# Hybrid decoder step: merge-gate tiles before the up-projections, kept in DRAM, and the first up-projection from halves

## The edit

All 72 gate jobs (24 tiles of 3 pieces) become a stage of their own, GP, ahead of all 72 up jobs, stage U. A gate job's tanh goes from ScalarE to one of four small buffers and a GpSimd DMA stores it in DRAM; the up's eviction reads the gate back from a ring of three row tiles (128 x 1088). The first branch's up job becomes 12 products of halves like the others. The three gate-path tensors (az, gz, mz) are stored and loaded again, split in halves. The 24 gates of the first branch fill the memory stage. The split of the output weights moves into stage U, and the halves of the merged sum get a buffer of their own.

```diff
-    pairs = lambda br: [(k, br, f, c) for f in range(KD) for c in range(3) for k in ("gate", "up")]
+    tiles = lambda kind, some: [(kind, t // KD, t % KD, c) for t in some for c in range(3)]
...
-    add("PA", pairs(0))
-    add("PB", pairs(1))
-    add("PM", pairs(2))
+    add("GP", tiles("gate", range(G0)))
+    add("U", tiles("up", range(3 * KD)))
...
-    return [STAGE["PA"][k + x]] if x < 2 - s % 2 else []
+    return [STAGE["GP"][k + x]] if x < 2 - s % 2 else []
...
+            def keep_gate(n):
+                _, br, f, c = JOBS[n]
+                c0, cw = CH[c]
+                m = GJ.index(n)
+                hv_wait_free(pool, n)
+                pool.dma_start(gates_kept[KD * br + f, :, c0:c0 + cw], gate_out[m % 4][:, 0:cw]).then_inc(gate_kept[m % 4], 16)
...
+            def load_gates(t):
+                n = job("up", t // KD, t % KD, 0)
+                if t >= 3:
+                    hv_wait_free(sp, n - 7)
+                sp.dma_start(gate_in[t % 3], gates_kept[t]).then_inc(gate_rows_in[t % 3], 16)
+            sp.wait_ge(az_out, 16)
+            sp.wait_ge(mz_out, 16 * (PT + 1))
+            sp.dma_start(Z[0][2], az_kept).then_inc(z_in[0], 16)
+            load_slot(U0)
+            load_slot(U0 + 1)
+            for i in range(4):
+                sp.wait_ge(gate_kept[i], 16 * len(GJ) // 4)
+            for t in range(3):
+                load_gates(t)
+            hv_wait_full(sp, GJ[-1])
+            sp.wait_ge(gz_out, 16 * (PT + 1))
+            sp.dma_start(Z[1][2], gz_kept).then_inc(z_in[1], 16)
+            for t in range(3, 3 * KD):
+                load_slot(U0 + t - 1)
+                load_gates(t)
+                if t == 4:
+                    sp.dma_start(Z[2][2], mz_kept).then_inc(z_in[0], 16)
+                if t == KD + 2:
+                    hv_wait_full(sp, job("up", 0, KD - 1, 2))
+                    load_set("o0", w_o[0, :, 0:W].rearrange("(k p) n -> p k n", p=P))
+                if t == 2 * KD + 2:
+                    hv_wait_full(sp, job("up", 1, KD - 1, 2))
+                    load_set("o1", w_o[0, :, W:2 * W].rearrange("(k p) n -> p k n", p=P))
...
-                elif kind == 0:
-                    i = LOAD_OF["pair", 0, f]
-                    pe.wait_ge(ring_in[i % 2], slot_count(i))
+                else:
+                    i = LOAD_OF["up", kind, f]
+                    w_hi, w_lo, _ = ring_of(i)
+                    pe.wait_ge(ring_split, i + 1)
                     if f == 0 and c == 0:
-                        pe.wait_ge(tr_free, TRN["tail", TS + 1] + 1)
-                    for k in range(KW):
-                        end = nc.tensor.matmul(bank[:, 0:cw], RA_up[i % 2][:, k, :], azT[:, k, t],
-                                               start=(k == 0), stop=(k == KW - 1))
...
+                        pe.wait_ge(z_split, KW * (kind + 1))
+                    b_hi, b_lo, _ = Z[kind]
                     end = split_product(bank[:, 0:cw], [(w_hi[:, k, :], w_lo[:, k, :], b_hi[:, k, t], b_lo[:, k, t])
                                                         for k in range(KW)])
...
+                        nc.scalar.activation(gate_out[m % 4][:, 0:cw], bank[:, 0:cw], ACT.Tanh, scale=0.5)\
+                            .then_inc(hv_free[n % 2], 1)
...
                     hv_wait_full(dve, n)
-                    hv_wait_free(dve, n - 1)
-                    m = ZJ.index(n - 1)
+                    dve.wait_ge(gate_rows_in[t % 3], 16 * (t // 3 + 1))
...
-                    nc.vector.scalar_tensor_tensor(out=out, in0=tanh[m % 2][:, 0:cw], scalar=1.0,
+                    nc.vector.scalar_tensor_tensor(out=out, in0=gate_in[t % 3][:, c0:c0 + cw], scalar=1.0,
                                                    in1=bank[:, 0:cw], op0=ALU.add, op1=ALU.mult).then_inc(hv_free[n % 2], 1)
...
+            for n in STAGE["U"]:
                 heavy(n)
...
+                if c == 1 and br == 0 and 3 <= f < 7:
+                    gate_path_low(1, f - 3)
+                if c == 1 and br == 1 and f < KW:
+                    gate_path_low(2, f)
+                if c == 1 and br == 1 and f >= 4:
+                    set_low("o0", f - 4)
+                if c == 1 and br == 2 and 3 <= f < 7:
+                    set_low("o1", f - 3)
+            for r in range(3):
+                merged_low(r)
```

More of the change, by code:

```diff
@@ L121 @@
 KJ = [n for n in NJ if JOBS[n][1] in ("k", "mk")]
-ZJ = [n for n, j in enumerate(JOBS) if j[0] == "gate" or (j[0] == "cols" and j[1] in ("az", "gz", "mz"))]
+ZJ = [n for n, j in enumerate(JOBS) if j[0] == "cols" and j[1] in ("az", "gz", "mz")]
+GJ = list(STAGE["GP"])
+SET_IN = {"mk": (4, 16), "mv": (5, 16), "q": (0, 32), "k": (1, 32), "gv": (2, 32), "mq": (3, 32), "mq2": (4, 32),
+          "o0": (5, 32), "o1": (0, 48)}
 SETS = ["v", "mk", "mv", "q", "k", "gv", "mq", "o0", "o1"]
 PLACES = {"v": (30720, 34816), "mk": (21760, 43008), "mv": (30720, 38912), "q": (43008, 34816),
-          "k": (30720, 38912), "gv": (39424, 21760), "mq": (26112, 46592), "o0": (45568, 35072),
-          "o1": (21760, 30720)}
+          "k": (30720, 38912), "gv": (39424, 21760), "mq": (26112, 46592), "o0": (17408, 21760),
+          "o1": (0, 4352)}
 def ring_loads():
@@ L136, in ring_loads @@
         elif j[0] in ("gate", "up"):
-            key = ("pair", j[1], j[2])
+            key = (j[0], j[1], j[2])
         else:
@@ L146 @@
 LOAD_OF = {key: i for i, (key, _) in enumerate(LOADS)}
-MZ0, PA0, PB0 = LOAD_OF["mz", 0], LOAD_OF["pair", 0, 0], LOAD_OF["pair", 1, 0]
+MZ0, PA0, U0 = LOAD_OF["mz", 0], LOAD_OF["gate", 0, 0], LOAD_OF["up", 0, 0]
 def next_load(n):
@@ L154, in next_load @@
         i = LOAD_OF[j[1], j[2]] + 1
-    elif j[0] == "up" and j[3] == 0:
-        i = LOAD_OF["pair", j[1], j[2]] + 1
+    elif j[0] in ("gate", "up") and j[3] == 1:
+        i = LOAD_OF[j[0], j[1], j[2]] + 1
     else:
         return None
-    return i if i < len(LOADS) and i not in (MZ0, PA0) else None
+    return i if i < len(LOADS) and i not in (MZ0, PA0, U0) else None
 NU = H * PT
@@ L344, in hybrid_step @@
         kTsM, PsM, aTsM = at(48640, [H, NMEM]), at(49664, [NMEM]), at(49920, [2, P])
-        kpageM = [at(35072 + 1024 * i, [2, W]) for i in range(2)]
-        vpageM = [at(37120 + 1024 * i, [2, W]) for i in range(2)]
+        kpageM = [at(26112 + 1024 * i, [2, W]) for i in range(2)]
+        vpageM = [at(28160 + 1024 * i, [2, W]) for i in range(2)]
         RC = [trio(f"rc{i}", 46592 + 2048 * i, 47616 + 2048 * i, [KD, P]) for i in range(2)]
-        RA = [trio(f"ra{i}", 39424 + 2560 * i, 40448 + 2560 * i, [KD, P]) for i in range(2)]
@@ L351, in hybrid_step @@
[L351 to L359, removed]
@@ L360, in hybrid_step @@
-        m_first = part("m_first_hi", 39424, [KD, P]), part("m_first_lo", 40448, [KD, P])
-        x_res, y_row = [at(42496 + 512 * i, [W]) for i in range(2)], [at(43520 + 512 * i, [W]) for i in range(2)]
+        mzT = at(21760, [KW, T])
+        RG = [trio(f"rg{i}", 39424 + 2048 * i, 40448 + 2048 * i, [KD, P]) for i in range(2)]
+        gate_out = [at(35072 + CHW * i, [CHW]) for i in range(4)]
+        Z = [trio("az", 17408, 21760, [KW, T]), trio("gz", 4352, 0, [KW, T]), trio("mz", 13056, 8704, [KW, T])]
@@ L363, in merged @@
+        merged_parts = [trio(f"merged{x}", 0, off, [4, T])[1:] for x, off in enumerate((26112, 30720))]
+        m_hi = part("merged_hi", 35072, [KD, T + NS_TOK])
+        RU = [trio(f"ru{i}", 44288 + 1024 * i, 44800 + 1024 * i, [KW, P]) for i in range(2)]
+        gate_in = [at(46336 + T * i, [T]) for i in range(3)]
+        tmp = [at(49600 + CHW * i, [CHW]) for i in range(2)]
+        x_res, y_row = [at(50328 + 512 * i, [W]) for i in range(2)], [at(8704 + 512 * i, [W]) for i in range(2)]
         def merged(f):
-            return merged_parts[f // 4][:, f % 4, :]
+            return merged_parts[f // 4][1][:, f % 4, :]
@@ L397, in hybrid_step @@
         ring_high, ring_split = sem("ring_high"), sem("ring_split")
-        wv_in = [sem(f"wv_in{c}") for c in range(4)]
-        w_set_in = {k: sem(f"w_{k}_in") for k in SETS[1:]}
-        mqb_in = sem("w_mq_second_in")
+        w_in_done = [sem(f"weights_in{c}") for c in range(6)]
         w4_high, w4_split = sem("w4_high"), sem("w4_split")
@@ L410, in hybrid_step @@
         rows_out = [sem("rows_out0"), sem("rows_out1")]
-        out_done, mv_out, mk_out, gz_out = sem("out_done"), sem("mv_out"), sem("mk_out"), sem("gz_out")
+        out_done, mv_out, mk_out = sem("out_done"), sem("mv_out"), sem("mk_out")
+        az_out, gz_out, mz_out = sem("az_out"), sem("gz_out"), sem("mz_out")
+        gate_kept = [sem(f"gate_kept{i}") for i in range(4)]
+        gate_rows_in = [sem(f"gate_rows_in{i}") for i in range(3)]
         tanh_done = sem("tanh_done")
@@ L442, in hybrid_step, with set_wait_in @@
         low_rows, rows_added = sem("low_rows"), sem("rows_added")
+        def set_wait_in(eng, kind):
+            x, count = SET_IN[kind]
+            eng.wait_ge(w_in_done[x], count)
         def map_of(u, c):
```

(186 more changed lines are left out.)

88 lines of the change are left out of this document (46 added, 42 removed).

## The program it belongs to

```python
proj = h @ w_in
(aq, ak, av, az, gq, gk, gv, gz, gr, mq, mz, gl) = jnp.split(proj, ...)
ua = (oa.reshape(B, T, A_WIDTH) * jax.nn.silu(az)) @ w_branch[0]     # differential attention
ub = (ob.reshape(B, T, G_WIDTH) * jax.nn.silu(gz)) @ w_branch[1]     # gated linear attention
um = (om.reshape(B, T, M_WIDTH) * jax.nn.silu(mz)) @ w_branch[2]     # cross-attention to memory
g_a, g_b, g_m = jnp.split(gl, N_BRANCH, axis=-1)
merged = jax.nn.sigmoid(g_a) * ua + jax.nn.sigmoid(g_b) * ub + jax.nn.sigmoid(g_m) * um
y = x + merged @ w_o
```

## Baseline

| what | us |
|---|---|
| median of 3 runs (1322.85 to 1326.15) | 1323.62 |
| profiled execution, its span | 1323.9 |
| PE busy | 1274.8 (96%), 7790 matmuls |
| weight loads of PE | 1110.3 (84%) |
| VectorE, ScalarE, GpSimd busy | 556.2, 455.2, 130.6 |
| DMA | 94.45 MB, mean 71 GB/s |
| chain that ended last | PE 88%, DVE 5%, ACT 3%, issue 2%, DMA 1% |

### One profiled run, no edit

How to read it: one execution, slowest core, us unless ns; L and a number is a source line. 1 busy time by engine, 2 the same in 40 slices (tenths; PEclk the granted TensorE clock), 3 DMA queues, 4 the chain that set the end, 5 groups by cost and what they waited for, 6 DMA issues and landing times.

```text
span 1323.9 us, 19380 instructions
## 1 busy us (share of the span) xinstructions
PE 1274.8 (96%) x7790; PEld 1110.3 (84%) x7790; DVE 556.2 (42%) x1213; ACT 455.2 (34%) x1023; POOL 130.6 (10%) x222
## 2 busy tenths in 40 slices
PE   6999999999899999999999999999999999999997
PEld 5788889887578877798777887788999999999886
DVE  5663335656863225368733443222132222222511
ACT  5553224545753244356523332212122111212200
POOL 0000000011120000000110000000122212222100
PEclk9999999999999999999899999999999999999999
DMA  8432111110015410011213204331111131110432
GB/s 269 145 112 88 41 48 44 33 33 17 1 45 163 160 52 17 16 40 61 69 49 99 85 1 134 112 110 48 49 40 32 48 112 49 48 49 6 155 102 71
DMA packets 89929, 94.45 MB, mean 71 GB/s; under 512 B 8498, under 2 KB 64626, under 8 KB 89714
## 3 DMA queue, kind: packets, MB, share of 16 engines
q1 hardware_dynamic: 85506, 79.33, 19.7%
q0 software_dynamic: 4336, 13.90, 2.9%
HBM read 79.32 MB, written 13.89 MB: 70 GB/s over the span
## 4 chain that ended last, share of the span: by engine, by line
PE 88%; DVE 5%; ACT 3%; issue 2%; DMA 1%; SPq 0%; POOL 0%; POOLq 0%; ACTq 0%; DVEq 0%
PE heavy L883 14%; PE heavy L884 14%; PE heavy L885 14%; PE heavy L895 8%; PE heavy L897 8%; PE heavy L896 8%; PE heavy L960 4%; PE scores L1010 2%; PE attended L1035 2%; PE scores L1278 1%; PE scores L1177 1%; PE transposed L987 1%; PE transposed L1024 1%; PE heavy L905 1%; PE heavy L906 1%
## 5 line engine op out<-in xcount | busy, mean ns | idle before, releaser
L1443 ACT ACTIVATE arena<-heavy 128x364 f32<-128x364 f32 (+1 forms) x108 | 50.9, 471 | 374.2 <-PE heavy L885 369.1
L883 PE MATMUL heavy<-h_hi,rc_hi 128*128 128x364 f32 (+1 forms) x384 | 132.1, 344 | 0.0
L884 PE MATMUL heavy<-h_lo,rc_hi 128*128 128x364 f32 (+1 forms) x384 | 127.5, 332 | 0.0
L885 PE MATMUL heavy<-h_hi,rc_lo 128*128 128x364 f32 (+1 forms) x384 | 127.5, 332 | 0.0
L883 PE MATMUL heavy<-h_hi,rp_hi 128*128 128x364 f32 (+1 forms) x384 | 126.3, 329 | 0.0
L884 PE MATMUL heavy<-h_lo,rp_hi 128*128 128x364 f32 (+1 forms) x384 | 126.1, 328 | 0.0
L885 PE MATMUL heavy<-h_hi,rp_lo 128*128 128x364 f32 (+1 forms) x384 | 126.1, 328 | 0.0
L1910 DVE SCALAR_TENSOR_TENSOR arena<-arena,heavy 128x364 f32<-128x364 f32 (+1 forms) x48 | 25.5, 532 | 211.6 <-PE heavy L885 211.6
L660 POOL TENSOR_TENSOR merged<-merged,arena 128x364 f32<-128x364 f32 (+1 forms) x48 | 66.8, 1392 | 440.1 <-DVE arena L1910 440.1
L883 PEld LDWEIGHTS heavy<-h_hi,rc_hi 128*128 128x128 f32 x384 | 73.8, 192 | 4.3 <-issue 3.5
L884 PEld LDWEIGHTS heavy<-h_lo,rc_hi 128*128 128x128 f32 x384 | 73.7, 192 | 0.0
(11 more groups left out here) (346 smaller groups left out, 2841.5 us busy)
## 6 DMA issues: line engine op xcount, KB each, us to landing
out<-arena POOLq DMA_DIRECT2D x36, 256.0 KB, 3.3
rc_whole<-w_in SPq DMA_DIRECT2D x16, 512.0 KB, 3.9
rp_whole<-w_in SPq DMA_DIRECT2D x16, 512.0 KB, 4.0
arena<-x_prompt SPq DMA_DIRECT2D x8, 512.0 KB, 5.5
arena<-cache_k_a SPq DMA_DIRECT2D x16, 256.0 KB, 3.5
arena<-cache_v_a SPq DMA_DIRECT2D x16, 256.0 KB, 3.8
ra_whole<-w_in SPq DMA_DIRECT2D x8, 512.0 KB, 4.1
arena<-cache_mem_k SPq DMA_DIRECT2D x8, 512.0 KB, 4.8
```

Source lines behind the costliest of these rows:

```text
L883: nc.tensor.matmul(out, a_hi, b_hi, start=(x == 0), stop=False)
L884: nc.tensor.matmul(out, a_hi, b_lo, start=False, stop=False)
L885: end = nc.tensor.matmul(out, a_lo, b_hi, start=False, stop=(x == len(terms) - 1))
L1443: nc.scalar.activation(tanh[m % 2][:, 0:cw], bank[:, 0:cw], ACT.Tanh, scale=0.5)\
```

## Measured

The edit hardly moved the run time (+0.42%).

The changed kernel takes 1329.47 us (median of 8 runs, 1326.47 to 1335.27) against 1323.48 us before (8 runs): ratio 1.0042, 95% interval 1.0026 to 1.0058. It is slower, by about 5.6 us. The profiled executions span 1328.2 and 1323.9 us, 4.3 us apart.

What follows compares the result with a forecast made beforehand. TensorE was taken to bound the kernel from the memory stage to the end, so only its work and new waits count. Terms: -11.3 - 4 + 5 + 4 + 3 + 2 = -1.3 us, about 1322 us; likeliest range 1310 to 1334.

Steps and rivals of the forecast that it cites:

- Products of halves save 11.3 us over the first branch's 24 up jobs: First branch's up jobs on TensorE: twelve products of halves take 1.98 us against 2.45 plain; 24 jobs save 11.3 us.
- Twelve gates in place of twelve plain up jobs as fillers of the memory stage hide about 4 us: Memory stage: some 17 us without weight loads remain as waits and slow small products; twelve longer fillers may hide about 4.
- The first gate read waits for the last store, about 5 us: After the last gate job: tanh, store about 3.3 us, load about 4, two banks covering only 4; about 5 us lost.
- Loads queue behind larger ones, about 4 us: Stage U: three loads of 2.1 to 2.2 MB, 6.5 us each, delay a few tiles 1 to 2 us; about 4 lost.
- GpSimd's adds and VectorE's splits, about 3 us: GpSimd's 1.39 us add comes every 1.98 us instead of 5.95, sharing turns with VectorE's splits; about 3 us lost.
- The first output tile waits for its low half, about 2 us: Start of the outputs: the first tile's low half comes behind the last evictions; about 2 us lost.
- The rival that the prediction named: Stage U: adds, splits and loads hold 48 later jobs some 0.3 us longer, 14 us not 7; about 1330; slower 0.33.

## Looking back

### Why the prediction was wrong

It forecast 1322 us, a gain of 1.3 us as the small difference of larger terms; the kernel took 1329.5 us, slower by 0.42%. That lies inside the range it gave (1310 to 1334 us), but on the other side of no change.

The main cause of the outcome: data for the up-projections arrives late after the gates have moved ahead of them. In the stage of the 72 up jobs (stage U), the first gate read waited for the last gate store, and four loads of up weights stood behind loads of 2.1 to 2.2 MB issued just before. With the first gate reads waiting only for their own stores, and the large loads issued in quarters, the kernel took 1316.5 us, ratio 0.9946 to the kernel before, instead of 1.0042: the two together cost 0.96%, about 12.7 us, the half clock (granted clock 0.50) behind their pauses included. Each repair alone brought the kernel to the time of before (0.9998 with the early reads, 1.0004 with the quarters). So the arithmetic gain is real, and lateness more than ate it.

Three steps of the prediction failed: room for 4 us in the memory stage that was not there, loads behind larger ones priced at 4 us where they cost 6.7, and pauses priced without the slow matmuls that follow them. A fourth, 3 us for GpSimd's adds, erred the other way. Term by term:

- *Products of halves save 11.3 us over the first branch's 24 up jobs.* Right as arithmetic: 2.45 us became 2.0, so 10.8. With the plain products put back into the changed kernel it lost 0.50%, about 6.6 us, because longer jobs hide part of the waits.
- *Twelve gates in place of twelve plain up jobs as fillers of the memory stage hide about 4 us.* They put 12 x (4.0 - 2.45) = 18.6 us of work there and the stage grew by 16.6 us (139.7 to 156.3), so by the two traces 2.0 us were hidden. Of these, 1.4 are the clock: the trace before has half clock at the head of that stage, its first eight matmuls taking 3.02 us instead of 1.99 in the trace after. The kernel with both repairs, whose trace has the same half clock there (0.99 over the stage, as before), took 157.7 us, which leaves 0.6 us hidden. The step that failed took all of the time without weight loads beyond the plain products, 17 us, for room. TensorE itself was idle for only 3.5 us of that stage before, and for 3.5 us after. No run tested other fillers.
- *The first gate read waits for the last store, about 5 us.* Right in its mechanism: tanh, store of 2.5 us and load of 3.6 us against what the two banks let PE go on with; a pause of 3.7 us and 11 matmuls at 0.30 us instead of 0.167, 1.5 us. The 1.5 us of half clock were not in the working, so the number came out partly by luck. Taking the wait away gave about 5.8 us.
- *Loads queue behind larger ones, about 4 us.* The mechanism was right and the size too small: four waits instead of three loads counted, 0.48, 1.30, 1.72 and 1.79 us, together 5.3 us, and about 1.4 us more at half clock behind the last. A large load, put at 6.5 us, took about 10 to land (9.9 to 10.7).
- *GpSimd's adds and VectorE's splits, about 3 us.* Nothing. With the two repairs PE needs 1.99 us a job in stage U and waits for neither, though a split grows from 1.28 to 2.06 us when an add has begun just before it. That the second bank's job of slack takes this up is argued, not tested.
- *The first output tile waits for its low half, about 2 us.* 2.6 us in the profile, in every run; VectorE's list has the low half right behind the last evictions, while the wait itself shows no releaser. When the half clock followed, as it did with the loads in quarters alone, the output stage took another 2.9 us.

What the sum had left out is the clock: of the pauses it forecast, it priced the idle time and not the matmuls behind it, 2.9 us in this trace (two stretches of about 11 matmuls). The timed runs point the same way: the mean granted clock was 0.992 over 23 runs of the kernel before and 0.989 over the 8 of the changed one, whose runs took from 1326.47 us at 0.992 to 1335.27 us at 0.984, about 1.1 us for each 0.001. By that an estimated 3 of the 5.6 us go with the clock. It was 0.992 again with both repairs, but 0.988 with the quarters alone, so the clock does not simply follow the number of pauses.

With the sizes of the traces (-10.8 - 2.0 + 5.2 + 6.7 + 2.6) the sum comes to +1.7 us; another 0.7 us lie in the output stage and about 0.6 us in the 48 gates, 0.4 of which are a gate job that waited for its bank while ScalarE cast the first gate path. The rest up to the trace's 4.3 us is mostly about 1 us of slower first matmuls behind five pauses, read from single matmuls and not tested.

The rival that the prediction named came out near the measured time (about 1330 us) by luck. It had the adds, splits and loads hold each later up job some 0.3 us longer, 14 us in place of 7, beside the wait for the first gate read. Stage U, up to the pause ahead of the outputs, took 156.8 us, 12.8 over its 144, but 5.2 of these are that first wait. What was left, 7.6 us, is the size of the 7 and not of the 14, and it came in four pauses with causes in the load order.

### What to carry to other kernels

When jobs are regrouped so that short ones stand together, price each load by its deadline in the new order, not by mean bandwidth: at 181 GB/s over the stage of the up jobs a 256 KB load still took up to 3.3 us longer (6.2 against 2.9) because 2.1 MB had been issued four microseconds ahead of it, and with two buffers it had 4.4 us. Cut large loads that are needed later into pieces, here a quarter for each tile of three jobs, and let a read back from DRAM wait for its own stores only. Time without weight loads is not idle time of TensorE; only the latter is room for more work. The Trainium skill's page "DMA: Bandwidth & Descriptors", section "Rules for kernel authors", asks for 1 MiB or more per DMA for the best bandwidth; here pieces of 0.5 MB ended the four waits for weights and moved the stage's bytes at 191 GB/s against 181 with whole loads (the same bytes in less time), so where a small load has a deadline behind them the measurement decides for the pieces.

### What was unexpected of the hardware

The half clock follows pauses unevenly. After the pause of 3.7 us ahead of the up jobs the granted clock was 0.50 for 11 matmuls in the changed kernel, and matmuls came at 0.30 us with the loads in quarters too. After its pauses of 0.5, 1.3 and 1.7 us the matmuls came at 0.17 us from the second on; after the one of 1.79 us 11 were slow, from 1.4 us after the restart on, and with the early gate reads none was after one of 1.80 us. The pause of 2.6 us ahead of the outputs stands in all five profiles. The half clock followed it with the early reads alone, with the loads in quarters alone and with the plain products put back (outputs 103.4, 104.7 and 103.1 us), and not in the changed kernel or with both repairs (101.8 us each). The first 6 us behind it, loads in quarters:

```profile
1218.10:1224.10 6.00, 6.00 (x14) 4.74 (x15) 2.31 (x4) 4.17 (x9) 0.00 (x0) 0.50 0.00 0
```

With both repairs, 26 matmuls instead of 14 in the same time:

```profile
1213.00:1219.00 6.00, 5.98 (x26) 4.97 (x27) 2.54 (x5) 4.21 (x9) 0.00 (x0) 1.00 0.00 0
```

What decides between the two was not tested.

Between VectorE's subtraction of 1,088 elements (1.28 us alone) and GpSimd's add (0.97 us alone) the one that starts first keeps its time and the other is longer. In the kernel before, all four subtractions of the third path began 0.16 us ahead of an add and took 1.28 us, the adds 1.95:

```profile
1002.23 1.29 DVE L1844 TENSOR_TENSOR mz_lo<-mz_whole,mz_hi 128x1088 fp32r<-128x1088 f32 x1
1002.39 1.95 POOL L660 TENSOR_TENSOR merged<-merged,arena 128x364 f32<-128x364 f32 x1 [4.08 <-DVE arena L1910]
```

With both repairs, all four began 0.44 us behind an add and took 2.06 us; that add is 1.35 us and not 0.97 because it had itself begun behind a shorter subtraction:

```profile
1119.53 1.35 POOL L695 TENSOR_TENSOR merged_whole<-merged_whole,arena 128x364 f32<-128x364 f32 x1 [1.01 <-DVE arena L1975]
1119.97 2.06 DVE L1912 TENSOR_TENSOR mz_lo<-mz_whole,mz_hi 128x1088 fp32r<-128x1088 f32 x1
```

So the adds averaged 1.08 us after the change against 1.39 before: 23 of the 48 had begun behind a subtraction before, 14 after.
